# The second half of a projection piece goes between the two halves of a turn, in the sample's looped attention heads

## The edit

For the sample (`NB == 2`), the second half of piece t + 1 is no longer issued right behind its first half, after "weigh" of tile t; it is issued after the first half of "turn" of tile t, ahead of the next scores and of the turn's second half. The landing copy that belongs to a piece's second half moves with it. This holds for t = 0 to 6 in the looped heads only.

```diff
-def beside_at(slots, proj):
+def beside_at(slots, proj, apart={}):
+
 
     out = [("split", 0)]
     for step in slots:
         if step[0] == "pieces":
-            for n in range(CUTS * step[1], CUTS * (step[1] + 1)):
+            for n in range(CUTS * step[1], CUTS * (step[1] + 1) - (step in apart)):
                 out += proj.piece(n)
         else:
             out.append(step)
+        for late in apart:
+            if step == apart[late]:
+                out += proj.piece(CUTS * (late[1] + 1) - 1)
     return out
...
-    stages = first, beside_at(slots, proj), alone, [s for s in slots if s[0] != "take"]
+    apart = {("pieces", t + 1): ("turn", t, 0) for t in range(NT - 1)} if NB == 2 else {}
+    stages = first, beside_at(slots, proj, apart), alone, [s for s in slots if s[0] != "take"]
```

## What the kernel has to compute

```
proj = h @ w_in
...
def block(args):                  # 128 queries of one head
    s = jnp.einsum('bhjqd,bhjkd->bhjqk', qblk, kt).astype(jnp.float32) * scale
    s = s - (slopes[:, None, None] * dist[None])[None, :, None]
    p = jax.nn.softmax(s, axis=-1)
    w = (p[:, :, 0] - lam * p[:, :, 1]).astype(vt.dtype)
    return jnp.einsum('bhqk,bhkv->bhqv', w, vt)
...
att = (rms_norm(att, subln_g) * (1.0 - lam_init)).reshape(B, T, ATT_WIDTH)
```

## Baseline

| what | before |
|---|---|
| time, median of 3 runs (us) | 2191.89 (2191.11 to 2194.22) |
| the profiled execution's own time (us) | 2191.68 |
| its span in the profile (us) | 2189.9 |
| TensorE (PE) busy | 2008.1 us, 92% |
| VectorE (DVE) busy | 1468.9 us, 67% |
| ScalarE (ACT) busy | 1111.4 us, 51% |
| granted TensorE clock in the sample's looped heads | 1.00 |

### Profiler output for the unedited kernel

The page is one execution under the profiler, slowest core; times in us unless marked ns, Lnnn a source line. Parts: engine busy times, 40 slices in busy tenths (PEclk is TensorE's granted clock), DMA queues, the critical chain, the costliest instruction groups (busy, mean ns, idle before and its releaser), DMA issues. The chain is left out here.

```text
span 2189.9 us, 43441 instructions
## 1 busy us (share of the span) xinstructions
PE 2008.1 (92%) x16048; PEld 1753.0 (80%) x16048; DVE 1468.9 (67%) x2769; ACT 1111.4 (51%) x1983; POOL 290.1 (13%) x419
## 2 busy tenths in 40 slices
PE   7999998899897899798899379999999999999996
PEld 6877876777786777676788279999999999999995
DVE  5466575666666577676348857777777777778876
ACT  5322322456565523265322156767666667667774
POOL 1101101000000011100122001111111111111234
PEclk9999998999998999999999689999999999999998
DMA  5211100100002122211233088787778787778995
GB/s 180 83 31 31 35 26 16 38 20 24 19 6 82 48 59 83 64 53 53 106 114 114 36 273 260 249 258 249 259 247 262 245 260 248 255 255 301 348 323 188
DMA packets 183465, 317.82 MB, mean 145 GB/s; under 512 B 11872, under 2 KB 82016, under 8 KB 183328
## 3 DMA queue, kind: packets, MB, share of 16 engines
q1 hardware_dynamic: 169984, 281.06, 38.1%
q0 software_dynamic: 8608, 30.68, 5.6%
q10 hardware_dynamic: 4736, 4.19, 0.6%
HBM read 279.97 MB, written 35.91 MB: 144 GB/s over the span
## 5 line engine op out<-in xcount | busy, mean ns | idle before, releaser
L2267 DVE TENSOR_TENSOR we_lo<-raw,we_hi 128x1024 fp32r<-128x1024 f32 x384 | 466.1, 1224 | 188.8 <-ACT we_hi L2192 187.8
L2158 PE MATMUL psum<-x_parts,we_hi 128*128 128x384 f32 x2048 | 585.0, 360 | 3.1 <-DVE we_lo L2267 3.1
L2160 PE MATMUL psum<-x_parts,we_lo 128*128 128x192 f32 x2048 | 513.4, 251 | 0.0
L2192 ACT CAST we_hi<-raw 128x1024 fp32r<-128x1024 f32 x384 | 400.1, 1054 | 156.6 <-PE psum L2160 93.3
L2160 PEld LDWEIGHTS psum<-x_parts,we_lo 128*128 128x128 f32 x2048 | 392.0, 191 | 0.6
L2158 PEld LDWEIGHTS psum<-x_parts,we_hi 128*128 128x128 f32 x2048 | 385.5, 188 | 4.1 <-issue 3.5
L599 PE MATMUL psum<-hT_hi,w_hi 128*128 128x512 f32 x512 | 215.5, 421 | 0.8 <-issue 0.8
L601 PE MATMUL psum<-hT_hi,w_lo 128*128 128x512 f32 x512 | 203.6, 398 | 0.0
L600 PE MATMUL psum<-hT_lo,w_hi 128*128 128x512 f32 x512 | 202.9, 396 | 0.0
L599 PE MATMUL psum<-hP_hi,w_hi 128*128 128x512 f32 x256 | 109.5, 428 | 15.9 <-DVE w_lo L572 11.6
L601 PEld LDWEIGHTS psum<-hT_hi,w_lo 128*128 128x128 f32 x512 | 97.8, 191 | 22.0
(11 more groups left out here) (313 smaller groups left out, 3774.0 us busy)
## 6 DMA issues: line engine op xcount, KB each, us to landing
raw<-in_w_gate SPq DMA_DIRECT2D x128, 512.0 KB, 4.7
raw<-in_w_up SPq DMA_DIRECT2D x128, 512.0 KB, 6.7
raw<-in_w_down SPq DMA_DIRECT2D x128, 512.0 KB, 5.0
w_raw<-in_w_in SPq DMA_DIRECT2D x96, 256.0 KB, 2.9
y_rows<-x SPq DMA_DIRECT2D x12, 512.0 KB, 2.6
h_rows<-h SPq DMA_DIRECT2D x12, 512.0 KB, 2.9
y<-y_rows SPq DMA_DIRECT2D x12, 512.0 KB, 7.9
w_raw_s<-in_w_in SPq DMA_DIRECT2D x16, 256.0 KB, 2.9
```

Of the source, the lines that this page charges most:

```text
L2158: pe.matmul(out[:, 0:2 * SLOTS], w_hi[:, s, at], x_parts[p][:, k, :, :], start=(k == 0), stop=False, skip_group_check=True)
L2160: mm = pe.matmul(out[:, SLOTS:2 * SLOTS], w_lo[:, s, at], x_hi[p][:, k, :], start=False, stop=(k == DT - 1), skip_group_check=True)
L2192: act.copy(w_hi[:, n % PARTS, :], raw[:, s, :]).then_inc(hi.sem, 1)
L2267: dve.tensor_tensor(w_lo[:, n % PARTS, :], raw[:, n % RAW, :], w_hi[:, n % PARTS, :].bitcast(F32), ALU.subtract).then_inc(lo.sem, 1)
```

## On the chip

| what | before | after |
|---|---|---|
| time, median of 9 runs (us) | 2191.89 (2190.17 to 2194.95) | 2200.04 (2195.95 to 2203.70) |
| the profiled execution's own time (us) | 2191.68 | 2200.94 |
| its span in the profile (us) | 2189.9 | 2199.2 |
| first turn of head 1 to the last half turn of head 3 (us) | 213.75 | 221.51 |

A forecast was written before the change was run, and what follows sets the result against it. The chain through VectorE was to outlast TensorE's work in the looped heads, with TensorE bounding what follows. Lengthened intervals (0.9 us) and the landing copy (1.05 us) gave some 1.95 us a head, 5.8 us for three: 2197.7 us, range 2193.5 to 2200.5.

The forecast's parts named there:

- the longer chain through VectorE: Looped heads, turn to turn: scores reach VectorE 1.37 us later, making the chain 7.51 us, 0.23 us a tile over TensorE's work.
- the landing copy: Head's end: the keys' copy, 1.05 us, moves on ScalarE right ahead of the take; the turn's second half comes 1.05 us later.
- It starts no earlier with less work ahead of it.: Head's first turn, which already waited 0.93 us for its weighing: no earlier start claimed, and no size given.
- The interval with the normalisation: One interval of a looped head, said to be bound by VectorE anyhow; no size given.
- The sum over the six intervals: Looped head, turn to turn: about four of six intervals lengthen, 0.9 us in sum.
- The way to the faster side: Waits on ScalarE's copies, 0.77 and 0.4 us a head, are filled, later scores harmless: 2188 us; faster by over 0.2%: 0.05.

## Looking back

### Why the prediction was right, and what its sum missed

The forecast was 2197.7 us, slower, with a range of 2193.5 to 2200.5; the measured 2200.04 us lies in it, near its upper end. The direction was right, and the longer chain through VectorE was there. But the sum lacked one term, the clock, and another, the landing copy, was too large and had the wrong cause. These two errors partly cancelled: without the clock the heads would have lost 4.6 us, with it 7.76, and the forecast was 5.8. That the number came so close owes something to luck; without the clock, too, the time would have been in the range.

The main cause of the measured outcome is the head's first turn. Before the change TensorE waited 0.93 us there for the weighing, with a whole piece done ahead of it; the change takes half a piece out from ahead of that wait and puts it behind, so the wait grows to 2.31 us and the 1.37 us of work is still to be done. Moving that half piece alone cost 6.9 us, ratio 1.0033, the same ratio as that of the whole change (8.15 us by the medians); moving the six others without it cost nothing that can be measured, ratio 1.0001 (0.9990 to 1.0012).

*"It starts no earlier with less work ahead of it."* This was said of the turn in which the head's first weighing is waited for, and it was right: the idle time grew by 1.38 us, and the half piece was handed on from tile to tile to the head's end. But the forecast gave this step no price; its sum put the loss on the later tiles and on the landing copy.

*The chain through VectorE becomes 7.51 us, 0.23 us more than TensorE's work.* Right: the tiles took 7.53 to 7.55 us, and TensorE waited about 0.25 us for the weighing in each. The interval with the normalisation did not grow; it shrank by 0.23 us. The sum over the six intervals was 1.02 us (1.02 - 0.23 + 0.23) where 0.9 was forecast. But these waits are no price of their own: with the first half piece left in place they were all there, and the first interval shrank from 7.32 to 6.19 us and paid for them.

*The landing copy delays the last turn by 1.05 us.* Size and cause were wrong: the head's end grew by 0.52 us (0.48 + 0.04), and not by the copy. ScalarE copied the second half of the seventh turn 0.69 us after TensorE had begun it, against 0.67 us before, with both parts of the landing copy ahead of it. That half turn itself came 0.51 us later, because the half piece, 1.37 us of work, now stands in a wait of 0.77 us.

With that, the move's own price was 1.54 us a head where 1.95 was forecast, 4.6 us for three heads instead of 5.8.

*The clock.* This is the term that was missing. The forecast took every matmul at the granted clock of 1.00 that the looped heads had had. After 2.2 to 2.3 us of idle time the clock fell to 0.50 for some 3.5 us in two of three heads, at 1.57 us a fall, 3.1 us in the profile. With the whole change and six unused matmuls in the idle time, the clock stayed at 1.00 in all three heads and the kernel was 4.65 us slower than before instead of 8.15, as the 4.6 us without the clock would have it; from the first head's first turn to the third head's last the two profiles lose 4.51 and 7.76 us. What is left open is why the second head was spared: its idle time was as long as that of the first and longer than that of the third, both in the changed kernel and in the one with the first half piece moved alone. So the length of the idle time by itself does not tell which head is hit. The wider spread of the changed kernel's nine runs (7.75 us against 4.8) would fit a number of falls that varies from run to run, but that is not shown.

*The way to the faster side*, filling the waits for ScalarE's copies: one of 0.43 us was filled and gone; that of 0.77 us near the end was filled too, but by a half piece that is longer than the wait, so the head's end grew.

### What to carry to other kernels

Before work is moved from ahead of a wait to behind it, ask for each wait who ends it: where an engine already waited for another's result, as here for the first weighing of a head, work taken away from ahead of it is added to the end. A loop's first iteration, in which the pipeline is filled, is to be read by itself; the steady tile hid what the first turn showed. And a longer idle time of TensorE costs more than its own length if the clock falls behind it, so the granted clock of the following stretch belongs into the sum.

### What the runs showed of the hardware

After an idle time of 2.2 to 2.3 us TensorE's granted clock fell from 2.4 to 1.2 GHz in four of six cases (two profiles with three heads each, with and without the other half pieces), 0.3 to 1.2 us after the engine had begun to work again. After idle times of 0.84 to 0.94 us at the same place it fell in none of nine (three profiles). The lower level lasted about 3.5 us in these rows, though the engine had work throughout, and a fall made the interval 1.6 us longer. With six matmuls of no use in the idle time the clock stayed at the upper level in all three heads.
